# Low-rank products and token sum of the first stage as single-pass products of high and low parts

## What was changed

The second low-rank products and the token sum take both sides rounded to the single-pass type, or in a high and a low part, and are made of two single-pass products each. The hidden values stand as high part over low part in 128 rows against the high part of the weights, and the high part again against their low part, with the bias rows at 64 and 96. VectorE makes the low parts (one more operation a unit ahead of the k factor, one a tile), ScalarE the high parts (a second tanh a unit, two copies a tile); at the start the weights and masks are rounded and split. In TensorE's queue the second low-rank products of a unit now stand within its own k product, ahead of block 3, and the first low-rank product of the next tile stands behind the token sum of the second half and two groups of transposes. ScalarE rounds the next tile's mix in the second half of a tile, not at the end of the first.

```diff
-        w2, a2 = sb("w2", [RANK + 1, D]), sb("a2", [RANK + 1, D])
+
+        typed = lambda name, shape, dtype: ctx.enter_context(nc.sbuf_tensor("a1_" + name, shape, dtype))
+        second = [[typed(f"{n}_{part}", [P, D], FP22) for part in ("high", "low")] for n in ("w2", "a2")]
...
+        hid_parts, hid_high = typed("hid_parts", [P, 2, P], FP22), typed("hid_high", [P, 2, P], FP22)
...
+        place = nc.sbuf_base
+        sq, lx = sb("sq", [P, HALF]), sb("lx", [P, HALF])
+        rk = sq
+        tw_high, tw_low = (nc.alloc_sbuf_tensor_at("a1_" + n, [P, HALF], FP22, offset=place + 4 * HALF * i) for i, n in enumerate(("tw_high", "tw_low")))
...
+            sp.wait_ge(bias_zeroed, 1)
+            for room, weight, row in ((bh, "a_w_w2", "a_w0"), (kh, "a_w_a2", "a_a0")):
+                for h in range(2):
+                    sp.dma_start(room[h][0:RANK, :], io[weight][0][:, halves[h]]).then_inc(second_loaded, 16)
+                    for at_row in BIAS_ROWS:
+                        sp.dma_start(room[h][at_row:at_row + 1, :], io[row][:, halves[h]]).then_inc(second_loaded, 16)
...
+            def product_of_parts(out, i, cols):
+                (high, low), rows_used = second[i], slice(0, BIAS_ROWS[1] + 1)
+                nc.tensor.matmul(out[:, :], hid_parts[:, i, :], high[:, cols], start=True, stop=False)
+                return nc.tensor.matmul(out[:, :], hid_high[rows_used, i, :], low[rows_used, cols], start=False, stop=True)
+
             def second_low(u):
 
-                pe.wait_ge(low_taken, u // 2 + 1)
-                wait(pe, tw_ready, u)
-                nc.tensor.matmul(pzw[:, :], hid_w[:, :], w2[:, halves[u % 2]], start=True, stop=True).then_inc(zw_filled, 1)
+                pe.wait_ge(hid_high_ready, 2 * (u // 2) + 2)
+                pe.wait_ge(hid_low_ready, u // 2 + 1)
+                if u == 0:
+                    pe.wait_ge(ones_ready, 2)
+                    pe.wait_ge(second_ready, 4)
+                wait(pe, tw_high_ready, u)
+                product_of_parts(pzw, 0, halves[u % 2]).then_inc(zw_filled, 1)
                 wait(pe, ta_ready, u)
-                nc.tensor.matmul(pza[:, :], hid_a[:, :], a2[:, halves[u % 2]], start=True, stop=True).then_inc(za_filled, 1)
+                product_of_parts(pza, 1, halves[u % 2]).then_inc(za_filled, 1)
...
-                if h == 1 and t < T:
-                    lora(t + 1)
                 pe.wait_ge(low_part_ready, t + 1)
                 pe.wait_ge(rough_ready, t + 1)
                 wait(pe, ks_ready, u)
-                gemm_of_parts(nc, pk[:, :], parts[t % 2], (wk, wk_low), halves[h],
-                              before=(lambda j: cuts.wait_for_block(pe, h, j)) if t == 0 else None).then_inc(k_filled, 1)
-                pe.wait_ge(tw_ready, u + 1)
+
+                def before(j):
+                    if t == 0:
+                        cuts.wait_for_block(pe, h, j)
+                    if j == 3:
+                        second_low(u)
+
+                gemm_of_parts(nc, pk[:, :], parts[t % 2], (wk, wk_low), halves[h], before=before).then_inc(k_filled, 1)
+                pe.wait_ge(tw_high_ready, u + 1)
+                pe.wait_ge(tw_low_ready, u + 1)
                 if u == 0:
-                    pe.wait_ge(masks_ready, 1)
+                    pe.wait_ge(cum_ready, 1)
 
                 wait(pe, lx_ready, u)
                 wait(pe, em_ready, u)
                 wait(pe, ep_ready, full_units(t, h))
-                nc.tensor.matmul(pincl[:, :], cum_masks[:, int(t == T), :], tw[u % 2][:, :], start=True, stop=True).then_inc(li_filled, 1)
+                nc.tensor.matmul(pincl[:, :], cum[:, int(t == T), :], tw_high[:, :], start=True, stop=False)
+                nc.tensor.matmul(pincl[:, :], cum[:, int(t == T), :], tw_low[:, :], start=False, stop=True).then_inc(li_filled, 1)
                 prev = (t - 1, 1) if h == 0 else (t, 0)
                 turns = list(groups(prev[0])) if u > 0 else []
                 for g in turns[:2]:
                     turn_out(*prev, g)
-                if u + 1 < UNITS:
-                    second_low(u + 1)
+                if h == 1 and t < T:
+                    lora(t + 1)
...
             lora(0)
-            second_low(0)
...
-                nc.scalar.activation(hid_w[0:RANK, :], plow[0:RANK, 0:P], ACT.Tanh)
-                nc.scalar.copy(hid_a[0:RANK, :], plow[RANK:2 * RANK, 0:P]).then_inc(low_taken, 1)
+                nc.scalar.activation(hidden[:, 0, :], plow[0:RANK, 0:P], ACT.Tanh).then_inc(hidden_ready, 1)
+                nc.scalar.copy(hidden[:, 1, :], plow[RANK:2 * RANK, 0:P]).then_inc(low_taken, 1)
+                act.wait_ge(hidden_ready, t + 1)
+                act.wait_ge(low_taken, t + 1)
+                nc.scalar.copy(hid_parts[0:RANK, :, :], hidden[:, :, :]).then_inc(hid_high_ready, 1)
+                nc.scalar.copy(hid_high[0:RANK, :, :], hidden[:, :, :]).then_inc(hid_high_ready, 1)
...
+                wait(act, ss_ready, u)
+                if u > 0 and full((u - 1) // 2):
+                    act.wait_ge(bonus_ready, full_units((u - 1) // 2, (u - 1) % 2) + 1)
+                nc.scalar.activation(tw_high[:, :], pzw[:, :], ACT.Tanh, scale=0.5).then_inc(tw_high_ready, 1)
...
+                if u > 0:
+                    take_second(u)
                 act.wait_ge(k_filled, u + 1)
-                wait(act, kp_ready, u - 1)
-                nc.scalar.copy(ks[h][:, :], pk[:, :]).then_inc(ks_ready, 1)
+                wait(act, kp_ready, u)
+                nc.scalar.copy(ks[:, :], pk[:, :]).then_inc(ks_ready, 1)
...
+            act.wait_ge(second_loaded, 16 * 12)
+            for (high, _), room in zip(second, (bh, kh)):
+                for h in range(2):
+                    nc.scalar.copy(high[0:RANK, halves[h]], room[h][0:RANK, :])
+                    nc.scalar.copy(high[BIAS_ROWS[1]:BIAS_ROWS[1] + 1, halves[h]], room[h][BIAS_ROWS[1]:BIAS_ROWS[1] + 1, :]).then_inc(second_high, 1)
             cuts.take_high(act, 0)
             take_hidden(0)
-            high_and_rough(0)
+            for i, ((high, _), room) in enumerate(zip(second, (bh, kh))):
+                for h in range(2):
+                    act.wait_ge(second_low_ready, 2 * i + h + 1)
+                    nc.scalar.copy(high[RANK:P, halves[h]], room[h][0:RANK, :]).then_inc(second_ready, 1)
+            act.wait_ge(masks_ready, 1)
+            nc.scalar.copy(cum[:, :, :], cum_masks[:, :, :]).then_inc(cum_ready, 1)
...
+            def hid_low(t):
+                dve.wait_ge(hid_high_ready, 2 * t + 1)
+                nc.vector.tensor_tensor(hid_parts[RANK:P, :, :], hidden[:, :, :], hid_parts[0:RANK, :, :].bitcast(F32), ALU.subtract).then_inc(hid_low_ready, 1)
...
+                dve.wait_ge(tw_ready, u + 1)
+                dve.wait_ge(tw_high_ready, u + 1)
+                wait(dve, ee_ready, u)
+                nc.vector.tensor_tensor(tw_low[:, :], tw[u % 2][:, :], tw_high[:, :].bitcast(F32), ALU.subtract).then_inc(tw_low_ready, 1)
...
+                used = slice(0, BIAS_ROWS[1] + 1)
+                for h in range(2):
+                    dve.wait_ge(second_high, 2 * i + h + 1)
+                    nc.vector.tensor_tensor(low[used, halves[h]], room[h][used, :], high[used, halves[h]].bitcast(F32), ALU.subtract).then_inc(second_low_ready, 1)
             low_part(0)
             for i in range(2):
                 cuts.take_low(dve, i)
+                if i == 0:
+                    hid_low(0)
```

More of the change, by code:

```diff
@@ L247, in phase_a1 @@
             parts.append((high, low, rough))
-        hid_w, hid_a = sb("hid_w", [RANK + 1, P]), sb("hid_a", [RANK + 1, P])
+        hidden = sb("hidden", [RANK, 2, P])
+        hid_parts, hid_high = typed("hid_parts", [P, 2, P], FP22), typed("hid_high", [P, 2, P], FP22)
         twice = lambda name, n=HALF: [sb(f"{name}{i}", [P, n]) for i in range(2)]
-        ta, ks, em, ee = (twice(n) for n in ("ta", "ks", "em", "ee"))
+        ta, em, ee = (twice(n) for n in ("ta", "em", "ee"))
+        ks = sb("ks", [P, HALF])
         at, bh, kh, rt = (twice(n) for n in ("at", "bh", "kh", "rt"))
@@ L256, in phase_a1 @@
         tw = twice("tw")
-        lx, ep, kku, sq, am, kp, rk = (sb(n, [P, HALF]) for n in ("lx", "ep", "kku", "sq", "am", "kp", "rk"))
+        ep, kku, am, kp = (sb(n, [P, HALF]) for n in ("ep", "kku", "am", "kp"))
+        place = nc.sbuf_base
+        sq, lx = sb("sq", [P, HALF]), sb("lx", [P, HALF])
+        rk = sq
+        tw_high, tw_low = (nc.alloc_sbuf_tensor_at("a1_" + n, [P, HALF], FP22, offset=place + 4 * HALF * i) for i, n in enumerate(("tw_high", "tw_low")))
         kkn = am
@@ L266, in phase_a1 @@
         rpar_loaded = sem("rpar_loaded")
+        second_loaded = sem("second_loaded")
         par_loaded, r_loaded, small_loaded = sem("par_loaded"), sem("r_loaded"), sem("small_loaded")
         x_loaded = [sem(f"x_loaded{i}") for i in range(2)]
```

(84 more changed lines are left out.)

## What the kernel has to compute

```python
D_MODEL = 1024; SEQ = 2048; CHUNK = 64; A_DECAY_RANK = A_ICLR_RANK = 64
dx = xprev - x
xr, xw, xk, xv, xa, xg = (x + dx * mu[j] for j in range(6))
r = xr @ w_in[0]
k = xk @ w_in[1]
...
w_log = -jax.nn.softplus(-(w0 + jnp.tanh(xw @ w_w1) @ w_w2)) - 0.5
decay = jnp.exp(-jnp.exp(w_log.astype(jnp.float32)))
a = jax.nn.sigmoid(a0 + (xa @ w_a1) @ w_a2)
kk = heads(k * k_k)
kk = kk / jnp.maximum(jnp.sqrt(jnp.sum(kk * kk, -1, keepdims=True)), 1e-12)
k = k * (1.0 + (a - 1.0) * k_a)
...
def step(S, inp):
    r_t, w_t, k_t, v_t, kk_t, a_t = inp
    sa = jnp.einsum('bhvk,bhk->bhv', S, -kk_t)
    S = (S * w_t[:, :, None, :] + sa[..., None] * (kk_t * a_t)[:, :, None, :]
         + v_t[..., None] * k_t[:, :, None, :])
    return S, jnp.einsum('bhvk,bhk->bhv', S, r_t)
```

## Baseline

| what | us |
|---|---|
| time, median of 3 runs | 1943.01 (1938.67 to 1970.53) |
| time of the profiled execution | 1942.32 |
| its span on the slowest core | 1940.6 |
| first stage, from 37 us to 510 us of the span: PE busy | 435.48 of 473 |
| the same: DVE, ACT, POOL busy | 311.05, 212.59, 81.06 |
| the same: granted TensorE clock, share of full speed | 0.98 |
| starts of three token sums in a row (halves 1, 0, 1; no r product) | 182.33, 193.15, 207.55 |

### Its profile

One profiled execution on the slowest core, in us unless ns is written; L12 is line 12 of the kernel. 1 busy time (PEld: TensorE's weight loads), 2 busy tenths in 40 slices (PEclk: granted clock), 3 DMA queues, 4 the chain that ended last, 5 costly groups with the idle time before them and its releaser, 6 DMA issues. The chain is left out here.

```text
span 1940.6 us, 39535 instructions; the slowest of 8 cores (1910.3 to 1940.6 us)
## 1 busy us (share of the span) xinstructions
PE 1637.1 (84%) x16428; PEld 1151.4 (59%) x16564; DVE 1103.8 (57%) x1970; ACT 773.6 (40%) x1346; POOL 448.5 (23%) x314
## 2 busy tenths in 40 slices
PE   5999999999669489999999999787765997799688
PEld 3555556555335377777777777777653553576554
DVE  5666766756376466666666666666444431444352
ACT  3444454433252254444454444333222321543331
POOL 1212221201036233333333333224110221000020
PEclk8999999999889699999999999898856998797799
DMA  6343333366672332222222222433336311802230
GB/s 164 126 168 126 120 124 117 129 209 193 181 230 98 110 89 78 74 82 67 78 79 89 67 89 56 118 113 106 105 120 196 110 47 54 250 12 76 88 132 19
DMA packets 134156, 217.81 MB, mean 112 GB/s; under 512 B 55142, under 2 KB 56966, under 8 KB 133980
## 3 DMA queue, kind: packets, MB, share of 16 engines
q1 hardware_dynamic: 133980, 215.28, 35.1%
HBM read 153.37 MB, written 61.88 MB: 111 GB/s over the span
## 5 line engine op out<-in xcount | busy, mean ns | idle before, releaser
L1486 ACT CAST a_tu<-a_pm 128x512 f16<-128x512 f32 x198 | 116.8, 590 | 250.0 <-PE a_pu L1298 250.0
L566 POOL TENSOR_TENSOR a_rn<-a_ss,a_minus_half 128x8 f32<-128x8 f32 x34 | 82.7, 2432 | 425.0 <-DVE a_ss L628 425.0
L702 PE MATMUL a_pk<-a_wk,a_mix_high 128*128 128x512 f32 x272 | 157.1, 578 | 15.1 <-DVE a_mix_low L592 14.5
L1618 DVE TENSOR_TENSOR a_sc<-a_psc,masks 128x512 f32<-128x512 f32 x136 | 87.6, 686 | 128.4 <-PE a_psc L1256 104.6
L1565 POOL TENSOR_TENSOR a_sc<-a_sc,masks 128x512 f32<-128x512 f32 x68 | 99.2, 1460 | 260.5 <-DVE a_sc L1618 260.5
L1296 PE MATMUL a_pm<-a_tu,a_mp 128*128 128x64 f16 x1584 | 124.6, 196 | 26.3 <-DVE a_mp L1658 26.3
L1658 DVE TENSOR_TENSOR a_mp<-a_pm,masks 128x512 f16<-128x512 f32 x198 | 128.2, 680 | 14.1 <-PE a_pm L1286 14.0
L1296 PEld LDWEIGHTS a_pm<-a_tu,a_mp 128*128 128x128 f16 x1584 | 107.5, 100 | 36.6 <-DVE a_mp L1658 31.5
L1298 PE MATMUL a_pu<-a_mp,a_tu 128*128 128x64 f16 x1584 | 124.0, 196 | 0.0
L1486 ACT CAST a_tu<-a_pu 128x512 f16<-128x512 f32 x198 | 118.5, 598 | 0.0
L1298 PEld LDWEIGHTS a_pu<-a_mp,a_tu 128*128 128x128 f16 x1584 | 105.2, 100 | 9.7
(11 more groups left out here) (337 smaller groups left out, 4533.5 us busy)
## 6 DMA issues: line engine op xcount, KB each, us to landing
factors<-a_stage SPq DMA_DIRECT2D x110, 256.0 KB, 2.4
a_wr<-in_a_w_in SPq DMA_DIRECT2D x8, 2048.0 KB, 10.2
a_xs<-in_x_tiles SPq DMA_DIRECT2D x21, 516.0 KB, 4.2
tok_b<-a_bh SPq DMA_DIRECT2D x34, 256.0 KB, 2.1
tok_k<-a_kh SPq DMA_DIRECT2D x34, 256.0 KB, 2.4
a_fac_a<-factors SPq DMA_DIRECT2D x17, 512.0 KB, 5.2
a_fac_t<-factors SPq DMA_DIRECT2D x17, 512.0 KB, 4.3
a_fac_k<-factors SPq DMA_DIRECT2D x17, 512.0 KB, 5.5
```

Source lines behind the costliest of these rows:

```text
L566: nc.gpsimd.tensor_tensor(rn[:, :], ss[:, :], minus_half[:, :].to_broadcast([P, HH]), ALU.pow).then_inc(rn_ready, 1)
L702: nc.tensor.matmul(out, high[:, j, :], w_high[:, j, cols], start=(j == 0), stop=False)
L1486: last = nc.scalar.copy(half_cols(tu[t % 2][:, group[g], i, :], b, i), src)
L1618: nc.vector.tensor_tensor(sc[:, 0:2 + t % 2:1 + t % 2, 4 * q + e:4 * q + 4:2, :], psc[e][:, :].rearrange("p (i n c) -> p n i c", i=2, n=2) ...
```

## On the chip

Faster: a run takes 1.2% less time than it did.

The changed kernel takes 1920.04 us (median of 21 runs, 1909.11 to 1973.69) beside 1941.75 us of the kernel before, run beside it: ratio 0.9877, 95% interval 0.986 to 0.9894. In the profiled executions the mean span of the eight cores falls from 1925.6 to 1899.7 us.

A forecast was written before the change was run, and what follows sets the result against it. The prediction took TensorE's queue to pace the first stage, with VectorE bounding first halves of tiles without r. Gains of 32 and 10 us less 5 at start-up summed to 37 us: 1908 us, range 1892 to 1928.

The forecast's parts named there:

- 1.2 us saved by the single passes in each of 34 units, 41 us: TensorE's queue, first stage: three f32 products a unit become two single passes each, saving 0.40 us three times.
- 32 us of both gains: Thirteen tiles without r: each goes from 25.2 to 22.7 us, 2.5 less, 32 us in all.
- 10.6 us from the first half's token sum to the second half's: Tiles without r: VectorE's work with the subtraction lets the next token sum come no sooner than some 10.6 us.
- The 9.65 us of VectorE's work: First half of a tile without r: VectorE's work runs from 193.97 to 203.62, before the added subtraction of 0.6 us.
- 12.1 in the other half: Second half of a tile without r, set by TensorE: 0.46 sum, 1.3 transposes, 3.7 low-rank, 6.5 k product.
- 10 us in the tiles with r: Four tiles with the r product, filled by TensorE: 2.4 us saved in each, 10 us in all.
- 5 us lost at the start: Start-up: twelve small loads, casts and subtractions precede the first k product; first token sum waits for a weight split.
- the later stages are untouched: After the first stage: later stages start behind a barrier, so the change leaves them as they were.
- The strongest case against: Token sum waits each unit for tanh, rounding, subtraction behind the k product: over 2 us in 34 units, 1955 with start-up.

## Review

### Why the prediction was right in its direction and range, and where its steps failed

The prediction was 1908 us (1892 to 1928) from a sum of 37 us won; 1920.04 was measured, some 24 us won. The direction and the range held, though a third of the forecast gain was missing (1943 less 37 is 1906, not 1908, which changes nothing here); the split of the gain did not hold.

**Main cause: the order, not the single-pass form.** With the order of the work alone changed and every product left in f32, the kernel is at 0.988 of the time before (0.9818 to 0.9942), and the changed kernel is at 0.9877. With the products alone changed and the order left, it is slower than before: 1.0077 (1.0038 to 1.0115). The first low-rank product, moved behind the token sum, no longer waits for the token difference and covers the wait for the low part of the mix. These two waits were 18.9 and 14.5 us of TensorE's time on one core before; with the order alone changed both are gone, and a tile without r went from 25.2 to 23.6 us. With the first low-rank product put back to its old place in the changed kernel, the time was 1993.9 us. What the other moves, of the second low-rank products and of ScalarE's rounding, are worth by themselves was not measured. The order also took 8.6 us off the time to the second token sum (53.8 to 45.2, mean of eight cores), where one wait for the token difference had been 5.6 us.

**Step that failed: 1.2 us saved by the single passes in each of 34 units, 41 us, as a gain beside that of the order.** An f32 product of 512 columns does hold the queue for 0.86 us and a single pass for 0.23. The Trainium skill ("FP8 and Floating Point Precision", "TensorE Precision Notes") gives four passes for true FP32, and the trace comes near with 0.86 / 0.23 = 3.7. But a term of busy time is worth what the wait behind it leaves. In the tiles without r, order alone (23.6 us a tile, TensorE 96% busy) and order with single passes (23.7, 88% busy) are equal: the freed time turned whole into waits. By halves, order alone has 10.6 and 13.0 us, the changed kernel 11.4 and 12.3: what the single passes win in the one half, VectorE's subtraction takes in the other. The prediction did name VectorE's queue as a bound and let only 32 us of both gains through in these tiles, but it didn't ask what the order alone would give under the same bound.

**Term mis-sized: 10.6 us from the first half's token sum to the second half's.** It is 11.4. The 9.65 us of VectorE's work was counted from its own start, and that start stands 1.0 us behind the token sum (0.8 in the trace before, 193.15 to 193.97, so the prediction's own rows gave 11.1), as ScalarE's copy of the k product comes between. The sum is 1.0 from token sum to start, 9.6 of work, 0.7 of the subtraction and 0.1 to issue. Without the subtraction the interval is 9.7. With 12.3 in place of 12.1 in the other half, the tiles without r gave 21.5 us and not 32, some 3 of it from a low clock of two cores in the profiled execution before.

**Term mis-sized: 10 us in the tiles with r.** They gave 5.5, and that from the single passes: with the order alone changed nothing was won there (129.4 us before, 129.6 with it), and with the products alone 7.2. The r product now comes sooner after the last one in the first half of a tile, and its weights (2 MB into one buffer, 10.0 us to land) aren't there: on one core it waits 6.5 us for them in all, 3.7 the longest time, where it was 1.5 in all before. With half of the weights loaded the last seven intervals between token sums took 119.1 us, 4.8 less, which is 10.3 under the kernel before: without this wait the term would have held.

**Term about right by luck: 5 us lost at the start.** 3.1 us were lost up to the second token sum, but as 8.6 won by the order, for which the prediction had no term of its own, and 11.7 lost by the high and low parts (5.2 of them are gone without the subtraction). ScalarE's timeline on the slowest core after the change shows what stands ahead of the first k product, which starts 7 us later (32.8 against 25.7, mean of eight cores):

```profile
13.49 0.62 ACT L591 CAST a_w_high<-a_bh 64x512 fp32r<-64x512 f32 x1 [11.40 <-DMA a_kh<-in_a_a]
14.12 0.61 ACT L592 CAST a_w_high<-a_bh 1x512 fp32r<-1x512 f32 x1
...
24.40 1.04 ACT L816 CAST a_wk<-a_wr 128x1024 fp32r<-128x1024 f32 x1 [0.28 <-DMA a_wr<-in_a_w_in]
...
26.73 1.14 ACT L598 CAST a_w_high<-a_bh 64x512 fp32r<-64x512 f32 x2
27.77 1.13 ACT L598 CAST a_a_high<-a_kh 64x512 fp32r<-64x512 f32 x2
28.93 0.40 ACT L600 CAST a_cum<-a_stage 128x256 fp32r<-128x256 f32 x1
29.24 1.04 ACT L538 CAST a_mix_high<-a_mix_k 128x1024 fp32r<-128x1024 f32 x1
```

The last block of the k weights is rounded some 4 us later than before (24.40 against 20.59 on the same core), its load being issued behind twelve small ones, and from there to the rounding of the mix (29.24) stand 3.2 us of new copies and casts (26.00 to 29.24). This was read from the traces; no run took the start-up work apart.

The forecast that the later stages are untouched held: the last token sum starts 23.9 us sooner and the time fell by some 24. The strongest case against, over 2 us of waiting at the token sum in every unit, did not come: in the tiles without r the wait is 1.3 us in one unit of two, and VectorE's full queue is its cause.

Whether order alone is faster than the changed kernel stays open. Its last token sum comes 5.4 us sooner (472.9 against 478.3), but the mean spans of the profiled executions are 1898.8 and 1899.7 us, and the intervals of the ratios don't tell the two apart.

### What to carry to other kernels

When a change both shortens work in a queue and moves work in it, price the two apart, each against the wait that ends last. What only shortened work ahead of a wait gave nothing here; what put ready work into the wait gave most of it (1.6 us a tile of two waits of 1.1, with a new one of 1.0 for the transposes). Count another engine's chain from the event that starts it to the event it releases, with the hand-overs at both ends, not from its first to its last instruction. An operation that feeds the critical engine at the end of another engine's full queue can cost as much as the work it makes cheaper.

### What the runs showed of the hardware that was not expected

A cast of one row of 512 values cost ScalarE 0.61 us and one of 64 rows 0.62. The four bias rows of the start-up cost as much as the four blocks of weights.
